# Two decoder layers on one core: both halves of a head's transposes copied by ScalarE, a second dense tile in three groups of matmuls, masks on 64 rows

**Trace summary.** The page is one execution under the profiler, slowest core; times in us unless marked ns, Lnnn a source line. Parts: engine busy times, 40 slices in busy tenths (PEclk is TensorE's granted clock), DMA queues, the critical chain, the costliest instruction groups (busy, mean ns, idle before and its releaser), DMA issues.

```text
span 768.9 us, 17011 instructions
## 1 busy us (share of the span) xinstructions
PE 754.0 (98%) x6318; PEld 705.9 (92%) x6318; DVE 566.0 (74%) x1017; ACT 403.6 (52%) x804; POOL 132.4 (17%) x224
## 2 busy tenths in 40 slices
PE   7999999999999999999999999999999999999996
PEld 7997898988889999999869989988888999999995
DVE  4474689998779576665774687999977876765676
ACT  5544377665556444444445545865655564444452
POOL 2431014330100033100600000444111000000023
PEclk9999999999999999999999999999999999999999
DMA  8988456666845688755528774666668466656631
GB/s 323 297 282 259 127 166 188 201 217 220 292 163 170 187 250 276 240 174 177 173 77 259 239 226 143 199 189 203 229 223 287 125 179 190 173 184 180 180 135 56
DMA packets 42938, 154.94 MB, mean 202 GB/s; under 512 B 6640, under 2 KB 7664, under 8 KB 42096
## 3 DMA queue, kind: packets, MB, share of 16 engines
q1 hardware_dynamic: 33952, 115.55, 48.0%
q0 software_dynamic: 8912, 38.37, 15.2%
HBM read 145.77 MB, written 13.34 MB: 207 GB/s over the span
## 4 chain that ended last, share of the span: by engine, by line
PE 83%; DVE 11%; issue 2%; DMA 2%; ACT 1%; SPq 0%; DVEq 0%
PE bank L739 22%; PE bank L740 22%; PE bank L741 22%; PE bank L757 4%; DVE w_lo L1318 2%; PE bank L967 2%; DVE probs L1533 2%; DMA ring<-weights_dram 2%; PE bank L750 1%; PE bank L1008 1%; PE bank L843 1%; DVE probs_t L1548 1%; DVE u_max L1508 1%; DVE u_max L1505 1%; PE bank L908 1%
## 5 line engine op out<-in xcount | busy, mean ns | idle before, releaser
L739 PE MATMUL bank<-x_hi,w_hi 128*128 128x264 f32 x1208 | 350.3, 290 | 2.6 <-DVE w_lo L1318 2.6
L1318 DVE TENSOR_TENSOR w_lo<-ring,w_hi 128x1024 fp32r<-128x1024 f32 x202 | 247.7, 1227 | 135.8 <-ACT w_hi L1116 132.2
L741 PE MATMUL bank<-x_lo,w_hi 128*128 128x264 f32 x1208 | 342.8, 284 | 0.0
L740 PE MATMUL bank<-x_hi,w_lo 128*128 128x264 f32 x1208 | 342.7, 284 | 0.0
L1116 ACT ACTIVATE w_hi<-ring 128x1024 fp32r<-128x1024 f32 x202 | 213.9, 1060 | 54.7 <-DMA ring<-weights_dram 24.4
L739 PEld LDWEIGHTS bank<-x_hi,w_hi 128*128 128x128 f32 x1208 | 227.7, 188 | 7.3 <-DVE w_lo L1318 3.5
L740 PEld LDWEIGHTS bank<-x_hi,w_lo 128*128 128x128 f32 x1208 | 227.9, 189 | 0.4
L741 PEld LDWEIGHTS bank<-x_lo,w_hi 128*128 128x128 f32 x1208 | 226.9, 188 | 0.0
L739 PE MATMUL bank<-h_rounded,w_hi 128*128 128x264 f32 x352 | 100.4, 285 | 0.2
L740 PE MATMUL bank<-h_rounded,w_lo 128*128 128x264 f32 x352 | 100.3, 285 | 0.0
L1168 ACT ACTIVATE h<-bank 128x264 f32<-128x264 f32 x88 | 34.9, 397 | 75.4 <-PE bank L741 69.8
(11 more groups left out here) (280 smaller groups left out, 1059.5 us busy)
## 6 DMA issues: line engine op xcount, KB each, us to landing
ring<-weights_dram SPq DMA_DIRECT2D x208, 512.0 KB, 3.8
cache_a<-kcmp_dram POOLq DMA_DIRECT2D x32, 128.0 KB, 4.1
cache_b<-vcmp_dram POOLq DMA_DIRECT2D x32, 128.0 KB, 3.8
cache_a<-ksel_dram POOLq DMA_DIRECT2D x32, 128.0 KB, 3.2
cache_b<-vsel_dram POOLq DMA_DIRECT2D x32, 128.0 KB, 2.9
kwin_out_dram<-kwin_dram POOLq DMA_DIRECT2D x8, 512.0 KB, 4.4
vwin_out_dram<-vwin_dram POOLq DMA_DIRECT2D x8, 512.0 KB, 6.1
cache_a<-kwin_dram POOLq DMA_DIRECT2D x2, 2048.0 KB, 11.6
```

The lines of the kernel that those rows point to most:

```text
L739: pe.matmul(out, w_high[:, k0 + k, :], high, start=(k == 0), stop=False)
L740: pe.matmul(out, w_rest[:, k0 + k, :], high, start=False, stop=False)
L741: ins = pe.matmul(out, w_high[:, k0 + k, :], rest, start=False, stop=(k == kn - 1))
L1318: dve.tensor_tensor(w_lo[:, slot % RING], ring[:, slot % RING], w_hi[:, d % HI_RING].bitcast(F32), ALU.subtract).then_inc(w_lo_ready, 1)
```

**Starting point.**

| what | value |
|---|---|
| median of 3 runs | 773.32 us (770.33 to 774.46) |
| the profiled execution | 771.31 us, span 768.9 us |
| TensorE busy | 754.0 us (98%) |
| VectorE busy | 566.0 us (74%) |
| ScalarE busy | 403.6 us (52%) |
| chain that ended last | TensorE 83%, VectorE 11%, issue 2%, DMA 2% |
| scaling of probabilities, L1533 | 128 instructions, 33.7 us in all |
| copy of one half of a turn on VectorE, L1548 | 0.56 us each |
| copy of the other half on ScalarE, L1237 | 0.49 to 0.51 us each |

**Reference program.**

```python
h = jnp.einsum('btd,de->bte', x, w_in)                       # 1024 -> 8496
(pu, pz, cb, cc, cx, cz, q, kc, vc, ks, vs, kw, vw, ng, az, mg) = jnp.split(h, offs, axis=-1)
...
s_s = jnp.einsum('bqgrh,bgqkh->bqgrk', qg, ks) * scale      # selected keys, causal
p_s = masked_softmax(s_s, m_s[:, :, :, None, :])
o_s = jnp.einsum('bqgrk,bgqkh->bqgrh', p_s.astype(vs.dtype), vs)
...                                                          # the same for the window, s_w, p_w, o_w
o = g[..., 0:1] * o_c + g[..., 1:2] * o_s + g[..., 2:3] * o_w
...
merged = (g_a * jnp.einsum('btc,cd->btd', y_a, proj_a) + g_b * jnp.einsum('btc,cd->btd', y_b, proj_b)
          + g_c * jnp.einsum('btc,cd->btd', y_c, proj_c))
y = jnp.einsum('btd,de->bte', merged, w_out)
out = layer_norm(ALPHA * x + y, ln_g, ln_b)
```

**Patch.** Six things are changed. (1) Both halves of a turn are copied by ScalarE. (2) VectorE scales the probabilities of a head in two tensor_tensor instructions with a broadcast factor instead of four tensor_scalar. (3) The causal mask is added by six bf16 matmuls with 64 rows each, on both row halves, instead of three with 128 rows. (4) In the first layer the first dense tile mixes its x_lo products in among the others; the second tile is made in three groups (all w_hi x_hi, all w_hi x_lo, all w_lo x_hi), and its rounding on ScalarE is in two halves. (5) In the second layer cmp_rope stands after tile 16 instead of 15 and the second cmp_sum after tile 18 instead of 16; in both layers k_split stands after tile 20 instead of 18. (6) z_all lies in the place of z_shift.

```diff
-    {10: [("cmp_k", 0)], 12: [("cmp_v", 0)], 13: [("cmp_sum", 0)], 15: [("cmp_rope", 0)], 16: [("cmp_sum", 1)]})
+    {10: [("cmp_k", 0)], 12: [("cmp_v", 0)], 13: [("cmp_sum", 0)], 16: [("cmp_rope", 0)], 18: [("cmp_sum", 1)]})
...
-    15: [("rope", 3)], 17: [("gate_in", 0), ("rope", 4)], 18: [("gates", 0), ("k_split", 0)], 19: [("rope", 5)], 
+    15: [("rope", 3)], 17: [("gate_in", 0), ("rope", 4)], 18: [("gates", 0)], 19: [("rope", 5)], 20: [("k_split", 0)],
...
+                def first_tiles():
+
+                    out, (w_high, w_rest) = out_bank("dense", 0)[:, 0:T], split_weight_at(SLOT_OF[0, "dense", 0])
+                    for pair in range(KT8 // 2 + 1):
+                        if pair < KT8 // 2:
+                            pe.wait_ge(x_hi_ready, pair + 1)
+                            for k in (2 * pair, 2 * pair + 1):
+                                pe.matmul(out, w_high[:, k, :], x_hi[:, k, :], start=(k == 0), stop=False)
+                                pe.matmul(out, w_rest[:, k, :], x_hi[:, k, :], start=False, stop=False)
+                        if pair:
+                            pe.wait_ge(x_ready, pair)
+                            for k in (2 * pair - 2, 2 * pair - 1):
+                                ins = pe.matmul(out, w_high[:, k, :], x_lo[:, k, :], start=False, stop=(k == KT8 - 1))
+                    ins.then_inc(slots_done, 1)
+                    out, s = out_bank("dense", 1)[:, 0:T], SLOT_OF[0, "dense", 1]
+                    w_high = w_hi[:, SPLIT_NO[s]]
+                    for k in range(KT8):
+                        if k % (KT8 // 2) == 0:
+                            pe.wait_ge(second_hi_ready, 2 * k // KT8 + 1)
+                        pe.matmul(out, w_high[:, k, :], x_hi[:, k, :], start=(k == 0), stop=False)
+                    for k in range(KT8):
+                        pe.matmul(out, w_high[:, k, :], x_lo[:, k, :], start=False, stop=False)
+                    w_rest = split_weight_at(s)[1]
+                    for k in range(KT8):
+                        ins = pe.matmul(out, w_rest[:, k, :], x_hi[:, k, :], start=False, stop=(k == KT8 - 1))
+                    ins.then_inc(slots_done, 1)
...
-                        def masked(bank_, parts, j):
-                            done(pe.matmul(parts, ident_b[:, :],
-                                           causal_b[:, :].unsqueeze(1).to_broadcast([P, parts.shape[1], P]),
-                                           start=False, stop=True, skip_group_check=True), step, i, j)
+                        def masked(blocks, g2, half):
+
+                            rows = slice(g2 * HD, g2 * HD + HD)
+                            return pe.matmul(blocks[:, :, half * HD:half * HD + HD], mask_pick[rows, half, :],
+                                             mask_rows[rows, :].unsqueeze(1).to_broadcast([HD, blocks.shape[1], HD]),
+                                             start=False, stop=(half == 1), skip_group_check=True)
...
-                        for g2 in range(2):
-                            masked(late[g2], late[g2][:, :].rearrange("p (a n) -> p a n", a=2)[:, :, P:2 * P], g2)
-                        masked(early, early[:, :].rearrange("p (a n) -> p a n", a=4), 2)
+                        late_blocks = [late[g2][:, :].rearrange("p (a n) -> p a n", a=2)[:, :, P:2 * P]
+                                       for g2 in range(2)]
+                        early_blocks = early[:, :].rearrange("p (a n) -> p a n", a=4)
+                        masked(early_blocks, 0, 0)
+                        pe.wait_ge(late_even, l * PAIRS + i + 1)
+                        masked(late_blocks[0], 1, 0)
+                        done(masked(late_blocks[0], 1, 1), step, i, 0)
+                        done(masked(early_blocks, 0, 1), step, i, 2)
+                        masked(late_blocks[1], 1, 0)
+                        done(masked(late_blocks[1], 1, 1), step, i, 1)
...
             act.wait_ge(landed[1], 16)
-            round_weight(1, 1)
+            for half in (slice(0, KT8 // 2), slice(KT8 // 2, KT8)):
+                act.activation(w_hi[:, 1, half, :], ring[:, 1, half, :], ACT.Copy).then_inc(second_hi_ready, 1)
...
                         emptied_by(act.activation(probs_t[:, i % 2, 0, :], bank[PT0][:, 0:384], ACT.Copy), step, i, 0)
+                        wait_filled(act, l, step, i, 1)
+                        emptied_by(act.activation(probs_t[:, i % 2, 1, :], bank[PT1][:, 0:384], ACT.Copy), step, i, 1)
...
-                        at = 0
-                        for j, n in enumerate((256, 256, 128, 128)):
-                            ins = dve.tensor_scalar(probs[:, i % 2, at:at + n], probs[:, i % 2, at:at + n],
-                                                    u_fac[:, i % 2, j:j + 1], None, ALU.mult)
-                            at += n
+                        for at, n in ((0, 2 * P), (4 * P, P)):
+                            part = probs[:, i % 2, at:at + 2 * n].rearrange("p (a n) -> p a n", a=2)
+                            of = at // (2 * P)
+                            ins = dve.tensor_tensor(part, part, u_fac[:, i % 2, of:of + 2].unsqueeze(2).to_broadcast(
+                                [P, 2, n]), ALU.mult)
...
-                    elif step == "turn":
-                        wait_filled(dve, l, step, i, 1)
-                        if i >= 2:
-                            wait_filled(dve, l, "pv", i // 2 - 1)
-                        emptied_by(dve.tensor_copy(probs_t[:, i % 2, 1, :], bank[PT1][:, 0:384]), step, i, 1)
```

More of the change, by code:

```diff
@@ L83 @@
 for _name, _n in (("rope_c", T), ("rope_s", T), ("cmp_c", CT), ("cmp_s", CT), ("ident", P), ("perm", P),
-                  ("causal", P), ("cmp_mask", 2 * CT), ("own_row", NB), ("own_head", 4 * P),
+                  ("mask_pick", 2 * P), ("mask_rows", HD), ("cmp_mask", 2 * CT), ("own_row", NB), ("own_head", 4 * P),
                   ("inv_count", 4 * CT), ("gate_head", HEADS), ("gate_type", 3),
@@ L322, in trunk @@
         page = sb("page", [1, NB * 2], I32)
-        causal_b = sb("causal_b", [P, P], BF16)
-        ident_b = sb("ident_b", [P, P], BF16)
+        mask_pick = sb("mask_pick", [P, 2, P], BF16)
+        mask_rows = sb("mask_rows", [P, HD], BF16)
         ones = sb("ones", [P, P])
         less_ones = sb("less_ones", [P, P])
-        z_all = sb("z_all", [P, T])
         eps = sb("eps", [P, 1])
@@ L360, in trunk @@
         z_shift, z_sum, mean_sq = tmp[:, 0, 0:T], tmp[:, 1, 0:T], tmp[:, 2, 0:T]
+        z_all = z_shift
         NE = HIST + SEQ
@@ L423, in trunk @@
         w_hi_ready, w_lo_ready = sem("w_hi_ready"), sem("w_lo_ready")
+        second_hi_ready = sem("second_hi_ready")
         output_ready, last_ready, centered = sem("output_ready"), sem("last_ready"), sem("centered")
@@ L442, in trunk @@
         max_ready, probs_ready = sem("max_ready"), sem("probs_ready")
-        early_odd = sem("early_odd_scores")
+        early_odd, late_even = sem("early_odd_scores"), sem("late_even_scores")
         k_hi_ready, k_split = sem("k_hi_ready"), sem("k_split")
@@ L570, in _ @@
             pool.wait_ge(consts_loaded, 16)
-            pool.tensor_copy(causal_b[:, :], c("causal"))
-            pool.tensor_copy(ident_b[:, :], ident).then_inc(tables_ready, 1)
+            pool.tensor_copy(mask_pick[:, :, :], c("mask_pick").rearrange("p (a n) -> p a n", a=2))
+            pool.tensor_copy(mask_rows[:, :], c("mask_rows")).then_inc(tables_ready, 1)
             pool.wait_ge(pages_loaded, 16)
@@ L689, in _ @@
             go()
-            pool.tensor_tensor(z_all[:, :], z_sum, z[:, KT8 - 1, :], ALU.add).then_inc(all_summed, 1)
+            pool.tensor_tensor(z_all, z_sum, z[:, KT8 - 1, :], ALU.add).then_inc(all_summed, 1)
             pool.wait_ge(win_copied, 2 * COPIES * DEPTH * 16)
@@ L768, in _ @@
                         elif i == 0:
+                            if l == 0:
+                                first_tiles()
+                                continue
                             outs, ws = [], []
@@ L779, in _ @@
                                                   start=(k == 0 and part is ws[n][0]), stop=False)
-                                if l == 0:
-                                    break
                             for n in range(2):
[L783 to L786, removed]
                                 for k in range(KT8):
@@ L901, in late_scores @@
                             q_of, k_of = factors(slice(g2 * HD, g2 * HD + HD), part)
-                            pe.matmul(late[g2][:, br * 2 * P:(br + 1) * 2 * P], q_of[:, P:2 * P],
-                                      k_of[:, 2 * br + gp, 0:2 * P], start=(br == 0 and part == 0), stop=False,
-                                      skip_group_check=True)
+                            return pe.matmul(late[g2][:, br * 2 * P:(br + 1) * 2 * P], q_of[:, P:2 * P],
+                                             k_of[:, 2 * br + gp, 0:2 * P], start=(br == 0 and part == 0), stop=False,
```

(16 more changed lines are left out.)

**After the run.** Change in run time: -1.0%.

The changed kernel takes 764.42 us (median of 6 runs, 761.32 to 767.0); 6 runs of the kernel before, some of them made with it, have a median of 770.65 us (770.3 to 774.5; the 773.32 us known before the change was the median of the first three). The ratio is 0.990, 95% interval 0.987 to 0.993: about 1% faster; the two medians alone differ by 0.8%. The six times lie in two groups: 761.3, 762.0 and 763.0 us, and 765.9, 766.6 and 767.0 us. The profiled execution (767.0 us, span 765.4) is of the upper group.

The account below looks back on a forecast made before the run. The prediction took TensorE to bound the kernel, busy in 98% of the span; 1.4 + 3.2 + 1.8 + 0.3 = 6.7 us, from 773.3 to 766.6 us, 8 in 10 between 763 and 771.

Parts of the forecast that it names:

- start: First layer's second dense tile: its 1.23 us wait for w_lo goes, first tile ends slightly sooner; 1.2 to 1.6 us.
- masks: Attention, both layers: mask matmuls spread over both 64-row halves take about half; 16 pairs at 0.2 us, 3.2 us.
- the copies of the turns: Attention turns: TensorE waits 2.3 us in six places for VectorE's copy; moving it to ScalarE gains 1.8 us.
- compress steps: Layer two: moving cmp_rope and k_split needn't end the 1.4 us w_lo wait near 451 us; counted 0.3 us.
- The named rival: Attention: ScalarE's two copies delay exp, TensorE waits 0.3 us at each of 32 heads; near 777 us if masks gain nothing.

**Why the prediction was right and wrong.**

The forecast was 766.6 us, 0.9% faster, by a sum of four gains on TensorE: start 1.4, masks 3.2, the copies of the turns 1.8, compress steps 0.3 us. The kernel became about 1% faster (764.42 us, inside the range of 763 to 771). The direction and the engine were right. Of the four terms none was, and a fifth was missing: in the profiled pair the start gave 0, the masks 2.2, the copies 3.9 and the compress steps 1.5 us, and 4.1 us were lost in layer one, 3.5 us in all. That the time still came out near the forecast is luck: terms too small and terms too large cancelled, half of the runs lie 4.4 us above the others on average, and the forecast started from 773.3 us where the kernel before has a median of 770.65.

**What sets the result: TensorE's bank waits in the attention stages, ended by ScalarE copying both halves.** With that one thing done in the kernel before, the two attention stages took 224.89 us instead of 228.81; with it undone in the changed kernel 4.6 of its 6.2 us were lost. The masks gave most of the rest, 2.2 us; 3.9 + 2.2 is 6.1 of the 6.2 us. The prediction gave the copies 1.8 us. Its step that failed is this term: it took its size from the idle time of TensorE's matmuls (2.3 us in six places), and counted less than that without saying why. A matmul stands in the trace for 0.27 to 0.29 us while the next can start after 0.11, so up to 0.16 us of each wait is covered by the matmul ahead and isn't idle time. The starts tell it: in front of the fourth transpose of a turn, where the second bank is awaited, the gaps sum to 7.31 us over 32 heads before and to 3.49 us (0.11 each) after. Eight of the 32 waited, and not six, and the wait was 3.8 us, not 2.3. The same shows in the kernel before in the list of who waited for the copied tile, where the weight loads have their own line:

```profile
  PEld bank L938: 4.4, 8
  PE bank L938: 2.3, 6
```

The Trainium skill, in "Perfetto Trace Analysis", section "Identifying the Most-Contended Engine", calls matmul busy time a poor measure of TensorE because its instructions are pipelined. The traces here agree: TensorE is 98% busy in both kernels, and in the same 97 us of layer one's attention it is busy for 96.0 us before and 97.0 us after, though the changed kernel's lead grew by 2.9 us there.

Why VectorE's copy came late shows in the timeline of the kernel before, one turn of layer two, in rows of TensorE, ScalarE and VectorE (start us, us, what):

```profile
523.53 0.27 PE L940 MATMUL bank<-cst,probs 128*128 128x128 f32 x1
...
523.51 0.49 ACT L1237 ACTIVATE probs_t<-bank 128x384 f32<-128x384 f32 x1 [2.24 <-PE bank L940]
...
525.97 0.68 DVE L1508 TENSOR_REDUCE u_max<-bank 128x2 f32<-128x512 f32 x1
526.68 0.56 DVE L1548 COPY probs_t<-bank 128x384 f32<-128x384 f32 x1
...
526.79 0.27 PE L940 MATMUL bank<-cst,probs 128*128 128x128 f32 x1
527.29 0.33 PE L938 MATMUL bank<-cst,probs 128*128 128x128 f32 x1 [0.23 <-DVE probs_t L1548]
```

ScalarE, which had stood idle 2.24 us, copies its half as soon as the first three transposes are done. The last three end at 523.8 us. VectorE, in order, has work of the pooling branch and three row reductions of the next pair ahead of it, and copies 2.9 us later; the next turn's fourth transpose starts 0.50 us after the third, of which the profile counts 0.23 as idle.

**Masks: 3.2 forecast, 2.2 measured** (what the attention stages lost with the old masks put back in the changed kernel). The forecast took half of the masks' cost to go, as the two halves of rows run together. They do, but half the cost didn't go. Timeline of TensorE in the changed kernel, last score matmul, masks, next tile:

```profile
108.39 0.28 PE L933 MATMUL bank<-h_rounded,z_rounded 64*128 64x256 f32 x1
108.51 0.40 PE L940 MATMUL bank<-mask_rows,mask_pick 64*128 64x128 bf16 x6
108.83 0.39 PE L740 MATMUL bank<-x_hi,w_hi 128*128 128x264 f32 x1
```

Six smaller matmuls take 0.32 us from the first to what follows, where three took 0.45 in the pair that the forecast used; over the 16 pairs the means are 0.33 and 0.42 us. Besides that the gap ahead of them fell from 0.21 to 0.11 us. The gaps in front of all mask matmuls, from start to start, sum to 4.63 instead of 7.03 us, 2.4 us less, of which 2.2 show in the stages.

**Start: 1.2 to 1.6 us forecast; 1.46 at the second tile, nothing in the end in the profiled run.** The wait for the second tile's w_lo ended as said; only "the first tile ends sooner" was wrong (0.05 us later). What the prediction did not ask is what an earlier tile sets off. Timeline of the changed kernel, DMA issue, ScalarE and TensorE:

```profile
13.32 3.23 SPq L487 DMA_DIRECT2D ring<-weights_dram  x2
...
23.71 1.06 ACT L1151 ACTIVATE w_hi<-ring 128x1024 fp32r<-128x1024 f32 x1 [4.20 <-DMA ring<-weights_dram]
...
26.09 0.39 PE L740 MATMUL bank<-x_hi,w_hi 128*128 128x264 f32 x1 [1.20 <-DVE w_lo L1356]
```

The next weight loads are issued at 13.3 instead of 14.8 us, 0.2 us behind the load of the constants, which had that 1.5 us to itself before. Now both are late: ScalarE waits 4.2 us for a tile, TensorE 1.2 us for its w_lo, and the constants take 10.6 us. Loads issued as close together did not always end so: in the changed kernel with the old masks, and with the new start alone, the same weight tile landed in 4.2 and 4.7 us (10.4 here), and leads of 1.6 and 1.2 us were still there when layer one's attention began. Done alone in the kernel before, the new start moved the median by nothing that can be measured (ratio 1.000). The Trainium skill's "DMA: Bandwidth & Descriptors", section "Queues, rings and completion order", states that each DMA engine takes packets in turn from the queues that have work for it. The delays of both loads in this trace agree with that, though no run isolates the mechanism, and why the delays differ from trace to trace stays open.

**The missing term: +4.1 us in layer one.** The forecast put at nothing what an earlier tile does to other loads. The constants come 5.4 us later, so the last page is issued 4.4 us later; there it takes 6.5 us to land instead of 2.5, TensorE waits 2.4 us for it, and its clock then falls for 3.4 us. With the old start put back in the changed kernel the constants took 5.4 us, the wait was gone and four runs lay between 764.4 and 764.8 us; with the page loads freed from the constants the wait was gone as well. The constants are also 10% larger after the change. With the old start the larger ones came in 5.4 us, but with the smaller ones and the new start they took 6.8 and 7.0 us and no trace has the wait, so the loss may need both.

The upper group of the changed kernel's times is 4.4 us above the lower on average. For the profiled run this fits: 767.0 us less the 4.1 and less the 1.5 us of the start's lost lead would be 761.4 us, and the fastest run took 761.3. This is an estimate, as none of the lower group was traced. But the page wait isn't the whole of the upper group. 3.4 us at half take 0.2% off the mean granted clock, which is 0.996 in the runs of 767.0 and 765.9 us and 0.999 in that of 766.6 us, so that one had no such fall. And with the page loads freed one run of four still took 765.65 us, and its trace shows waits for w_lo in the first nine tiles and no page wait.

**Compress steps of layer two: 0.3 forecast, 1.5 in the profiled pair.** The 1.4 us wait for a w_lo near 452 us is gone. But in three other kernels with the new order this stretch gained 0.5, 0.5 and 1.2 us, in a fourth (VectorE's copy put back) it lost 0.2, and in two with the old order it lost 0.35 and 0.5. The DMA share is 1.00 or more from 436 to 448 us in the kernel before, and weights arrive there at varying times. How much the new order is worth stays open.

**The named rival did not come.** The fear was that ScalarE's two copies make each head's exp late, and that TensorE then waits some 0.3 us per head. After the change no wait of TensorE names ScalarE, and with the copy alone the attention stages gained 3.9 us.

**What to carry to other kernels.**

Size a wait of TensorE by the starts of its matmuls, not by its idle time (here the starts gave 3.8 us, the weight loads' waits 4.4 and the matmuls' idle time 2.3), and ask which in-order engine stands with other work between a bank's filling and its copy. Where a start is bound by DMA, making one tile earlier moves the loads behind it, and may gain nothing: look for what else is loading at that moment, and follow the one with the long chain behind it. When a kernel's times fall in two groups, compare the same tile in two traces before averaging them.

**What the runs showed of the hardware.**

- A wait of 2.4 us cost 4.1 us: the granted clock went to half 1.5 us after TensorE had resumed, and stayed there for 3.4 us. With VectorE's copy put back a wait of 2.4 us at the same place came with 3.4 us at half too, but these began 0.5 us before the wait ended, and the cost was 3.9 us. Waits of 1.2 to 2.0 us for w_lo in the other traces were not followed by a fall.
- A load of 917.5 KB took 5.2 and 5.9 us when the next weight load was issued 1.5 us after it, and 6.8 and 7.0 us when the two were issued within 0.2 us. One of 1013.5 KB took 5.4 us in the first case, and 9.0 and 10.6 us in the second (all as GpSimd's wait for it).
- Six 64-row bf16 mask matmuls, side by side on both row halves, took 0.33 us a pair of heads where three of 128 rows took 0.42 (mean of 16 pairs, from the first start to the next work): a fifth less, not half.
